# Transposes of x and of the keys by TensorE in every block, with another order at the start and at the end

### What is the reference?

```python
h = rmsnorm(x, norm_gain)
q, f_logit, i_in, z_a, u, gate_b, gate_c, z_b = split(h @ w_in)      # 8 x 512 columns
f = lb + (1 - lb) * sigmoid(f_logit); k = 1 - f                        # 4 heads of 128
o_a = hgrn2_chunkwise(q, log(f), k, i_in)                              # gated linear recurrence
o_a = grouped_rmsnorm(o_a, hgrn_norm_gain, 4) * silu(z_a)
y_b = gate_b * causal_depthwise_conv(gate_c * u, conv_w)               # width 3
o_b = grouped_rmsnorm(y_b, conv_norm_gain, 8) * silu(z_b)
out = rmsnorm(x + concat(o_a, o_b) @ w_out, final_norm_gain)
```

### Which lines change?

- Tiles 8 to 15 of x and the keys of blocks 1 to 3 are transposed by TensorE too. Tiles are copied out of PSUM by ScalarE, keys by VectorE. The transposing DMAs are gone.
- At the start the gain is one load on ScalarE's queue. Tile 0 is normalised in two halves straight from the PSUM banks of the gain. The filler matmuls become 4, 2, 2, 0. Tiles 0 and 1 are copied to hT by ScalarE, 2 and 3 by VectorE. The first values stand ahead of the transposes of tiles 4 and 5; the squares of tiles 6 and 7 stand earlier.
- At the end the partial means go from ScalarE to GpSimd, and the last tile is weighed in two halves on VectorE, where before GpSimd multiplied by the gain and VectorE and ScalarE by the root.
- Tiles 1 to 3 of x stay on GpSimd's queue, in front of the weights.

```diff
 # SyncE
-            def transpose_x(t):
-                sp.wait_ge(v_xn, t + 1)
-                ...
-                sp.dma_start_transpose(out=hT[t // 4 % 2][:, :, i * 128:(i + 1) * 128],
-                                       in_=xn_home(t)).then_inc(d_hT[i], 16)
-            def transpose_k(j, h):
-                ...
-                sp.dma_start_transpose(out=ktok[:, :, h * 128:(h + 1) * 128],
-                                       in_=kinv[:, h, :]).then_inc(d_kt[h], 16)
             load_x(0)
-            for hf in range(2):
-                sp.dma_start(out=(rso, rsc)[hf][0:1, :], in_=ng_d[:, hf * 512:(hf + 1) * 512]).then_inc(d_gbc, 16)
...
 # TensorE
-            def first_keys(i):
+            def keys(j, i):
-                bank, prev = tr.put(("k", 0, i))
+                bank, prev = tr.put(("k", j, i))
...
-            warm(8)
-            pe.wait_ge(d_gbc, 32)
+            warm(4)
+            pe.wait_ge(d_gbc, 16)
...
             for t in range(3):
                 transposes(t)
-                warm((8, 4, 0)[t])
+                warm((2, 2, 0)[t])
...
+            first_values(0)
             transposes(4)
-            first_values(0)
+            first_values(1)
             transposes(5)
-            first_values(1)
...
             for j in range(NB - 1):
                 for i in range(4):
                     inproj(j + 1, GF, i)
-                    if j == 0 and i:
-                        first_keys(i - 1)
+                    if i:
+                        keys(j, i - 1)
                 for i in range(4):
                     scores(j, i)
                     v_tile(j + 1, i)
+                    if i == 0:
+                        keys(j, 3)
...
                 for c in range(4):
                     inproj(j, GZB, c)
+                if j + 2 < NB:
+                    transposes(4 * j + 8)
+                    transposes(4 * j + 9)
                 first_outproj(j)
+                if j + 2 < NB:
+                    transposes(4 * j + 10)
                 for i in range(1, 4):
+                    if j + 2 == NB:
+                        keys(j + 1, i - 1)
                     outproj(j, i, 0)
+                    if j + 2 < NB and i == 1:
+                        transposes(4 * j + 11)
                     outproj(j, i, 1)
 # ScalarE
+            act.dma_start(out=grow, in_=ng_d).then_inc(d_gbc, 16)
...
-            copy_hT(2)
+            copy_hT(0)
+            copy_hT(1)
...
+                    copy_hT(4 * j + 8)
                     square_x(4 * j + 11)
+                    copy_hT(4 * j + 9)
                 square_out(4 * j)
+                    copy_hT(4 * j + 10)
                 square_out(4 * j + 1)
+                    copy_hT(4 * j + 11)
                 square_out(4 * j + 2)
...
-                mean_last(i, 0)
                 square_last(i, 1)
...
 # VectorE
+            def first_normalise():
+                ...
+                for hf in range(2):
+                    ...
+                    ins = dve.scalar_tensor_tensor(out=xn_home(0)[:, cs], in0=x_tile(0)[:, cs], scalar=rstd[:, 0:1],
+                                                   in1=bank[:], op0=ALU.mult, op1=ALU.mult)
+                    ins.then_inc((v_x0, v_xn)[hf], 1)
+                dve.tensor_copy(out=gbc[:, 512:D], in_=bank[:]).then_inc(v_g, 1)
...
+            def copy_k(j, i):
+                ...
+                dve.tensor_copy(out=ktok[:, i, :], in_=bank[:, 0:512]).then_inc(v_kt, 1)
...
             def final_last():
-                dve.wait_ge(p_pre, 1)
-                dve.wait_ge(a_r2, 13)
-                dve.tensor_scalar(out=xa[0][:, 0:512], in0=xa[0][:, 0:512], scalar1=rstd2[:, NT - 1:NT],
-                                  scalar2=None, op0=ALU.mult).then_inc(v_fin, 1)
+                dve.wait_ge(a_r2, 8)
+                for hf in range(2):
+                    cs = slice(hf * 512, (hf + 1) * 512)
+                    dve.scalar_tensor_tensor(out=xout[3][:, cs], in0=xout[3][:, cs], scalar=rstd2[:, NT - 1:NT],
+                                             in1=fgbc[:, cs], op0=ALU.mult, op1=ALU.mult).then_inc(v_fin, 1)
 # GpSimd
-            def weigh_last(hf):
-                ...
+            def mean_last(i, hf):
+                ...
```

More of the change, by code:

```diff
@@ L121, in build_nc @@
         xout = onx + bbx
+        grow = bb[0:1, 0:2, :].rearrange("p a b -> p (a b)")
         xhome = {0: xa[0][:], 1: xa[1][:], 2: onx[0], 3: onx[1], 4: mixf[:, 0:D], 5: mixf[:, D:2 * D]}
@@ L135, in build_nc @@
         d_out = [sem(f"d_out{i}") for i in range(4)]
-        d_hT = [sem(f"d_hT{i}") for i in range(4)]
-        d_kt = [sem(f"d_kt{h}") for h in range(4)]
         d_wo = sem("d_wo")
@@ L142, in build_nc @@
         a_r2 = sem("a_r2")
-        a_fin, p_pre = sem("a_fin"), sem("p_pre")
+        p_mean = sem("p_mean")
         a_tab, a_exp, a_ssq, a_ln0, a_rstd, a_hT = (
@@ L150, in build_nc @@
         a_csq, a_cln, a_crs = sem("a_csq"), sem("a_cln"), sem("a_crs")
-        a_g, v_g, v_one = sem("a_g"), sem("v_g"), sem("v_one")
+        a_g, v_g, v_one, v_x0 = sem("a_g"), sem("v_g"), sem("v_one"), sem("v_x0")
         v_hT, v_kt = sem("v_hT"), sem("v_kt")
@@ L206, in hT_ready @@
             if t < 4:
[L207 to L210, removed]
+                return ((a_hT, 1), (a_hT, 2), (v_hT, 1), (v_hT, 2))[t]
+            return a_hT, t - 1
         def read(key):
@@ L252, in store @@
                 else:
-                    sp.dma_start(out=out_d[t * 128:(t + 1) * 128, 0:512], in_=xa[0][:, 0:512]).then_inc(d_out[i], 16)
-            def transpose_x(t):
-                sp.wait_ge(v_xn, t + 1)
-                if t % 4 == 0:
-                    sp.wait_ge(ps.full, ps.get((GZB, t // 4 - 2, 3))[1])
-                i = t % 4
-                sp.dma_start_transpose(out=hT[t // 4 % 2][:, :, i * 128:(i + 1) * 128],
-                                       in_=xn_home(t)).then_inc(d_hT[i], 16)
-            def transpose_k(j, h):
-                if h == 0:
-                    sp.wait_ge(sx.full, sx.get(("u", j - 1, 3))[1])
-                sp.wait_ge(v_kinv, 4 * j + h + 1)
-                sp.dma_start_transpose(out=ktok[:, :, h * 128:(h + 1) * 128],
-                                       in_=kinv[:, h, :]).then_inc(d_kt[h], 16)
+                    sp.dma_start(out=out_d[t * 128:(t + 1) * 128, 0:512], in_=xout[i][:, 0:512]).then_inc(d_out[i], 16)
             load_x(0)
-            for hf in range(2):
-                sp.dma_start(out=(rso, rsc)[hf][0:1, :], in_=ng_d[:, hf * 512:(hf + 1) * 512]).then_inc(d_gbc, 16)
             sp.wait_ge(d_w[GU], 16)
@@ L281, in sp_program @@
                 load_xo(j, 2)
-                if j + 1 < NB:
-                    for h in range(4):
-                        transpose_k(j + 1, h)
                 load_xo(j, 0)
                 load_xo(j, 1)
[L287 to L291, removed]
+                if j == 0:
+                    load_x(12)
+                    load_x(13)
                 load_xo(j, 3)
@@ L303, in transposes @@
                     pe.wait_ge(*read(prev))
+                if t == 0:
+                    pe.wait_ge(v_x0, 1)
                 pe.wait_ge(v_xn, t + 1)
@@ L378, in first_keys @@
                 if i == 0:
-                    pe.wait_ge(v_kinv, 4)
+                    pe.wait_ge(v_kinv, 4 * j + 4)
                 for h in range(4):
@@ L402, in update @@
                     pe.wait_ge(a_v, 4 * j + 4)
[L403 to L407, removed]
+                pe.wait_ge(v_kt, 4 * j + i + 1)
                 for h in range(4):
@@ L486, in pe_program @@
                 bank, _ = ps.put(("g", 0, hf))
-                pe.matmul(bank[:], Tst[0][0:1, 0:128], (rso, rsc)[hf][0:1, :], start=True,
+                pe.matmul(bank[:], Tst[0][0:1, 0:128], grow[:, hf * 512:(hf + 1) * 512], start=True,
                           stop=True).then_inc(ps.full, 1)
@@ L514, in pe_program @@
                     inproj(j + 1, GF, i)
-                    if j == 0 and i:
-                        first_keys(i - 1)
-                if j == 0:
-                    first_keys(3)
+                    if i:
+                        keys(j, i - 1)
                 for i in range(4):
@@ L638, in square_last @@
                                accum_out=ss3[:, 2 * i + hf:2 * i + hf + 1]).then_inc(a_ssq2, 1)
[L640 to L647, removed]
             def rstd_last(i):
@@ L652, in rstd_last @@
                 act.wait_ge(a_ssq2, 4 * (NB - 1) + 2 * i + n + 1)
-                act.wait_ge(a_r2, 3 * i + n)
+                act.wait_ge(p_mean, i + n)
                 act.activation(out=sums, in_=sums, func=AF.Ln, scale=1.0 / D,
                                bias=ss3[:, 2 * i + n - 1:2 * i + n]).then_inc(a_r2, 1)
-                act.wait_ge(a_r2, 3 * i + n + 1)
+                act.wait_ge(a_r2, 2 * i + 1)
                 act.activation(out=rstd2[:, NT - 4 + i:NT - 3 + i], in_=sums, func=AF.Exp,
@@ L790, in act_program @@
             rstd_x(0)
```

(87 more changed lines are left out.)

### What does the profiler show before the change?

One profiled execution on the slowest core, in us unless ns is written; L12 is line 12 of the kernel. 1 busy time (PEld: TensorE's weight loads), 2 busy tenths in 40 slices (PEclk: granted clock), 3 DMA queues, 4 the chain that ended last, 5 costly groups with the idle time before them and its releaser, 6 DMA issues.

```text
span 336.6 us, 6274 instructions; the slowest of 8 cores (333.3 to 336.6 us)
## 1 busy us (share of the span) xinstructions
PE 318.3 (95%) x1728; PEld 157.2 (47%) x1728; DVE 239.0 (71%) x409; ACT 215.8 (64%) x420; POOL 43.4 (13%) x97
## 2 busy tenths in 40 slices
PE   7697999999989999999999999999999999989992
PEld 2386544544434444544444444544444445543441
DVE  3636765889986647999876756889855569966364
ACT  4559967777865429886674437877564253778474
POOL 8432300000210124000020220000000120000004
PEclk9999999999999999999999999999999999997997
DMA  7999999999284884200614961000504330700114
GB/s 175 209 227 228 175 165 212 200 191 164 71 183 133 182 253 164 89 4 0 100 26 127 126 250 65 0 1 3 125 0 128 104 147 1 251 1 0 62 65 187
DMA packets 25093, 40.33 MB, mean 120 GB/s; under 512 B 16226, under 2 KB 16354, under 8 KB 24292
## 3 DMA queue, kind: packets, MB, share of 16 engines
q1 hardware_dynamic: 21028, 25.44, 26.4%
q0 software_dynamic: 3744, 14.22, 22.8%
q10 hardware_dynamic: 288, 0.28, 0.2%
HBM read 38.42 MB, written 8.39 MB: 139 GB/s over the span
## 4 chain that ended last, share of the span: by engine, by line
PE 82%; DVE 8%; issue 5%; ACT 2%; POOL 1%; POOLq 1%; DVEq 0%; ACTq 0%
PE ps L343 46%; PE ps L451 11%; PE ps L368 6%; PE ps L468 4%; PE sx L479 2%; DVE xn L940 2%; PE ps L358 2%; PE ps L322 1%; PE ps L487 1%; PE sx L393 1%; PE tr L443 1%; PE sx L410 1%; PE sx L436 1%; PE ob L343 1%; POOLq L1357 1%
## 5 line engine op out<-in xcount | busy, mean ns | idle before, releaser
L343 PE MATMUL ps<-hT,wg 128*128 128x512 bf16 x624 | 143.3, 380 | 0.4 <-ACT sa L783 0.2
L343 PEld LDWEIGHTS ps<-hT,wg 128*128 128x128 bf16 x624 | 59.7, 98 | 69.2 <-issue 3.5
L343 PE MATMUL ps<-hT,wp 128*128 128x512 bf16 x232 | 52.8, 379 | 0.0
L451 PE MATMUL ps<-wout,mixT 128*128 128x512 bf16 (+1 forms) x200 | 42.1, 370 | 0.0
L343 PEld LDWEIGHTS ps<-hT,wp 128*128 128x128 bf16 x232 | 22.4, 98 | 25.3
L451 PEld LDWEIGHTS ps<-wout,mixT 128*128 128x128 bf16 x200 | 19.6, 98 | 22.1
L783 ACT ACTIVATE sa<-ps 128x512 f32<-128x512 f32 x30 | 17.5, 597 | 15.7 <-PE ps L343 11.5
L368 PE MATMUL ps<-wp,hT 128*128 128x512 bf16 x96 | 22.7, 379 | 0.0
L726 ACT ACTIVATE Rbf<-Tst,dec 128x128 bf16<-128x128 f32 x60 | 19.0, 393 | 1.4 <-DVE Tst L1015 1.4
L1094 DVE TENSOR_TENSOR on<-ps,on 128x512 f32<-128x512 f32 x16 | 10.7, 688 | 11.2 <-PE ps L473 7.0
L1094 DVE TENSOR_TENSOR bb<-ps,bb 128x512 f32<-128x512 f32 (+1 forms) x17 | 11.1, 657 | 9.5 <-PE ps L451 5.9
(11 more groups left out here) (164 smaller groups left out, 517.1 us busy)
## 6 DMA issues: line engine op xcount, KB each, us to landing
wg<-w_g POOLq DMA_DIRECT2D x5, 1024.0 KB, 41.8
xa<-x SPq DMA_DIRECT2D x9, 512.0 KB, 4.2
bb<-x SPq DMA_DIRECT2D x8, 512.0 KB, 4.4
on<-x SPq DMA_DIRECT2D x8, 512.0 KB, 4.3
out<-on SPq DMA_DIRECT2D x8, 512.0 KB, 2.7
out<-bb SPq DMA_DIRECT2D x7, 512.0 KB, 2.6
wp<-w_p POOLq DMA_DIRECT2D x12, 256.0 KB, 18.5
wout<-w_out POOLq DMA_DIRECT2D x1, 2048.0 KB, 67.3
```

Of the source, the lines that this page charges most:

```text
L343: ins = pe.matmul(bank[:], w, hT[j % 2][:, k, :], start=(k == 0), stop=(k == 7))
L451: ins = pe.matmul(bank[:, 0:b - a], mixT[:, k, i * 128:(i + 1) * 128], wout[:, k, a:b], start=(n == 0), stop=(n == 7))
```

### How long did it take before?

| | |
|---|---|
| time, median of 3 runs | 338.52 us (338.4 to 338.64) |
| profiled execution: time, span of its slowest core | 338.3 us, 336.6 us |
| spans of the 8 cores | 333.3 to 336.6 us |
| TensorE (PE) busy | 318.3 us, 95% |
| VectorE (DVE) busy | 239.0 us, 71% |
| ScalarE (ACT) busy | 215.8 us, 64% |
| GpSimd (POOL) busy | 43.4 us, 13% |
| chain that ended last | PE 82%, DVE 8%, issue 5%, ACT 2% |
| DMA packets | 25093, of which 16226 under 512 B |

### What was expected?

TensorE was taken to bound the kernel where the change acts, in a nearly unbroken chain of work. Sum: 338.5 + 6.2 (transposes) + 0.6 (late tiles) - 2.0 (start) - 0.4 (end) = 342.9 us, range 340.4 to 345.3.

### Did it help?

The kernel now needs 0.64% more time.

The changed kernel takes 340.4 us against 338.4 us (medians of five runs each): 1.0064 times as long, with a 95% interval of 1.0041 to 1.0087. One run of the changed kernel took 385.89 us, in a slower state that the kernel before shows too (392.34 us once), and the ratio is of the others. It is slower, but by 2.0 us where 4.4 were forecast.

What follows compares the result with a forecast made beforehand.

Steps and rivals of the forecast that it cites:

- The start: Kernel start: values fed first and tile 0 without the gain's copies cut TensorE's 4.3 us wait; 2 us gained.
- The transposes on a filled TensorE: From the end of the first block to the last projections: 112 added transposes lengthen the kernel by their own 6.2 us.
- two late tiles: Tiles 11 and 15: normalised after the first output tile's residual, about 0.3 us of stall each, 0.6 us together.
- The end: Kernel end: ScalarE's product no longer waits for GpSimd, two VectorE halves in sequence replace it; about 0.4 us gained.
- a rival: Start gives 4.5 us, block 0 hides keys' copies and about 2 us of waits: 338.0 us; within 0.2% given 0.06.
- The risk named in the forecast: At the start, fewer filler matmuls may leave the first real matmuls at half speed for a while; no separate size.
- the 4 us or so called possible: At the start: the possible gain from TensorE's 4.3 us wait for normalised tiles, of which 2 us was counted.

### Why was the prediction right in direction and wrong in size?

The forecast was +4.4 us (342.9, range 340.4 to 345.3); measured were +2.0 us. The direction held because its main term held. The start was forecast 2.7 us too good, and two gains of together 5.2 us stood in the sum at nothing; that these misses partly cancel is luck.

**The transposes on a filled TensorE: +6.2 us, and 0.6 us for two late tiles. Right, if a little small.** This is the main cause of the outcome. In the four stretches where the 64 transposes of tiles and the 48 of keys stand, the changed kernel is 7.4 us longer than the kernel before, against 6.8 forecast, and with the transposing DMAs back alone it took 334.38 us instead of 340.4. Eight transposes took 0.45 us there, as at the start: 0.056 us each. The Trainium skill, "TensorE: Matmul & The Clock Gate", section "Wait — 56ns, not 53.3ns?", gives 55.6 ns from start to start for back-to-back matmuls of 128 columns at the full clock, and the trace agrees for these transposes. The two tiles normalised late cost 0.4 us each, for which 0.3 was assumed. That the DMAs cost TensorE nothing was nearly right: with them back alone, a load behind them on SyncE's queue came late on four of eight cores, and TensorE waited 0.8 us there.

**The end: 0.4 us gained. Near for the last products and the final store (0.3 us), but the last block ahead of them, put at nothing, is the largest miss.** The step that failed is the reading of TensorE's waits: the prediction took from that view only the 4.3 us for normalised tiles, and the next wait in it, 3.1 us for the squares of conv groups with 2.1 us of it in the last block and the rest in block 0, has no term in the sum, though the change moves that very square forward on ScalarE (in lines that the diff ahead does not show). In the last block the stretch with this wait became 3.0 us shorter. With that order alone put back the kernel took 343.63 us, 3.2 more than the changed kernel: 1.6 us for the order on a core at full clock, and about 1.7 us more on the cores whose granted clock falls to half for 3.4 us after the wait. That stretch of half clock was visible before as well, in six of eight cores near 302 to 308 us.

**Block 0: nothing in the sum; a rival said that it hides the keys' copies and about 2 us of its waits for ScalarE and VectorE. The rival was right here.** Block 0 became 2.2 us shorter because the change takes two waits of TensorE away: tile 9 is no longer normalised on VectorE in front of the last conv product, whose square the sum waits for (1.1 us), and the fourth keys stand behind the first scores and values, so that the scores no longer wait for them and their copy (1.1 us). With these places alone put back the kernel took 342.38 us, 2.0 more.

**The start: 2.0 us gained. Wrong in sign: 0.7 us lost.** Tile 0 is transposed earlier, as forecast (at 8.8 us, before at 10.4, medians of the cores), but tiles 1 to 3 wait for their x as before, and the copies to hT, which now stand behind ScalarE's squares as the forecast noted, hold TensorE for 1.1 us on every core. The risk named in the forecast, first matmuls at half speed with fewer fillers, came true: the granted clock came to full (2.4 GHz) only between 15.6 and 22.3 us, and on seven of eight cores the first eight matmuls of the forget gate took 1.87 us instead of 1.04. With the fillers alone put back it was full by 14.7 us on every core, the start became 1.1 us shorter, and the kernel took 339.01 us, 1.4 less (likely, but not clear of the noise of the times). So the clock is about 1.1 of the 2.7 us between forecast and measured. The rest does not come back with the fillers: with them the start is 0.3 us shorter than before and not 2, and TensorE waits 0.8 to 2.8 us for weights there, where it waited 0.8 us at most before. The step that failed here is the size of what was taken off: of the 4 us or so called possible, the forecast kept 2 for late tiles, copies and clock together, and the weights had no term. What each other part of the new start is worth by itself was not measured.

In sum: +7.4 for the transposes and +0.7 for the start, less 2.2 for block 0, 3.0 for the last block's order and 0.3 for the end is +2.6 us on the median core. The kernels with one part put back say the same in time: 6.0 for the transposes and 1.4 for the fillers, less 3.2 and 2.0 for the orders of the last block and of block 0, is +2.2 us, and 2.0 were measured. The end's 0.3 us was not tested alone. The rival with 338.0 us (its terms as given come to 338.4) was right on block 0, but needed the start to give 4.5 us, and the start gave none.

### What carries over to other kernels?

On an engine that is busy without a break, moved work costs its own length and the waits that it brings: here 7.4 us in all, of which 6.2 are the transposes' own and 0.8 two late tiles. So such a term can be summed from the rows. What decides the rest are the few waits that this engine has: go through all of them, the longest first, and ask of each whether the diff moves what ends it. And a wait of TensorE can cost twice: here 1.6 us for itself, and on some cores 1.7 more by the matmuls at half clock behind it.

### What did the runs show that was not expected?

- A single wait of 2.07 us near 301 to 306 us was followed by 3.4 us of half granted clock on 6 of 8 cores in the kernel before and on 4 of 8 in the changed kernel with ScalarE's order of the last block put back; near that place on none of the 32 cores of four kernels without this wait. The cores that fall are not the same in the two traces, and in both the slowest core is one of them. Two waits for weights near 25 to 28 us, 2.84 us with the fillers put back and 3.15 us with ScalarE's order put back, each on one core, came with half clock too, for 3.4 and 6.8 us.
- Outside the start and the places named, stretches of 50 to 70 us agree between different kernels to 0.1 us in the medians of the cores (from the first masked scores of block 2 to the first conv gate of block 3: 72.02 us in four kernels), so differences of 0.1 us in a stretch can be read even where the timed interval is 0.5%.
- With the transposing DMAs back, VectorE stood idle for 4.29 us until a load landed that was queued behind them on SyncE, although no engine waited for a transposing DMA itself.
